# A hybrid decoder layer on 8 cores: x tiles turned one piece later, and two pieces of z moved into the convolution's phase

### What is the reference?

```python
def hybrid_layer(x, conv_state, ssm_state, mem_k, mem_v, ...):
    hn = rmsnorm(x, norm_g)                              # x: 2048 (prompt) rows x 1024
    proj = jnp.einsum('btd,de->bte', hn, w_in)           # w_in: 1024 x 7696
    gm_uv, gm_gate, ssm_z, ssm_xbc, ssm_dt, mem_q, mem_gate = jnp.split(proj, SPLIT_POINTS, axis=-1)
    a_out, v_rows = gmlp_branch(gm_uv, ...);  a_out = a_out * silu(gm_gate)
    b_out, ssm_new, conv_new = mamba2_branch(ssm_z, ssm_xbc, ssm_dt, conv_state, ssm_state, ...)
    c_out = memory_branch(mem_q, mem_gate, mem_k, mem_v)
    mixed = jnp.concatenate([a_out, b_out, c_out], axis=-1)
    return x + jnp.einsum('bte,ed->btd', mixed, w_out), ssm_new, conv_new, v_rows

def mamba2_branch(z, xbc, dt_raw, ...):
    xbc, new_conv = causal_conv(xbc, conv_state, conv_w, conv_b)   # depthwise, width 4, then silu
    dt = softplus(dt_raw + dt_bias);  a = -exp(a_log)
    y, h_new = ssd_scan(xs, dt, a, bm, cm, ssm_state)              # 16 heads x 64, state 128, chunks of 128
    y = (y + d_skip * xs) * silu(z)
    ...
```

### What was edited?

From tile 8 on, the tile is turned behind the piece `MEAN_AT + 4`, where it was `MEAN_AT + 3`; tiles 4 to 7 stay. The pieces (2, 0) and (2, 1) of z are projected behind the pieces 29 and 39 of the convolution. What is left of z is listed in `LATE_Z`, and the insertions between its pieces move on so that as many pieces as before stand ahead of the first of them.

```diff
-    TURN_AT = {t: MEAN_AT[t] + 3 for t in range(4, 19)}
-
-    Z_AT = {18: (0, 0), 20: (1, 0), 22: (0, 1), 24: (1, 1), 31: (0, 2), 34: (1, 2), 41: (0, 3), 44: (1, 3)}
+    TURN_AT = {t: MEAN_AT[t] + (3 if t < 8 else 4) for t in range(4, 19)}
+
+    Z_AT = {18: (0, 0), 20: (1, 0), 22: (0, 1), 24: (1, 1), 31: (0, 2), 34: (1, 2), 41: (0, 3), 44: (1, 3),
+            29: (2, 0), 39: (2, 1)}
+    LATE_Z = [(2, q) for q in range(2, 5)] + [(c, q) for c in range(3, 7) for q in range(5)] + [(7, q) for q in range(3)]
...
-        for c in range(2, 8):
-            for q in range(5 if c < 7 else 3):
-                project("z", c, q, SEVEN)
-                if (c, q) == (2, 4):
-                    cumulated()
-                if (c, q) == (3, 3):
-                    split_rows()
-                if (c, q) == (4, 1):
-                    conv_tails()
+        for c, q in LATE_Z:
+            project("z", c, q, SEVEN)
+            if (c, q) == (3, 1):
+                cumulated()
+            if (c, q) == (3, 4):
+                split_rows()
+            if (c, q) == (4, 3):
+                conv_tails()
...
# ScalarE: the evacuations follow LATE_Z; of its insertions
-                if (c, q) == (2, 1):      # exp and ln of dt
+            if (c, q) == (2, 3):
-                if (c, q) == (3, 1):      # decays, weights
+            if (c, q) == (3, 2):
-                if (c, q) == (4, 0):      # copies of the split rows
+            if (c, q) == (4, 1):
```

More of the change, by code:

```diff
@@ L1938, in scalar_program @@
             evacuate("z", c, 4)
-        for c in range(2, 8):
-            for q in range(5 if c < 7 else 3):
-                evacuate("z", c, q)
-                if (c, q) == (2, 1):
[L1943 to L1948, removed]
-                if (c, q) == (3, 1):
[L1950 to L1954, removed]
-                if (c, q) == (4, 0):
[L1956 to L1960, removed]
@@ new lines, in scalar_program @@
+        for c, q in LATE_Z:
+            evacuate("z", c, q)
+            if (c, q) == (2, 3):
+                ac.wait_ge(*D.at("dt", "abs"))
+                e.activation(tmpA, tmpA, AF.Exp, scale=-1.0).then_inc(*A.mark("step"))
+                after()
+                e.activation(tmpA, tmpA, AF.Ln, bias=1.0).then_inc(*A.mark("dt", "ln1p"))
+                ac.wait_ge(*D.at("dt", "floor"))
+                e.activation(tk[1], tmpB, AF.Ln).then_inc(*A.mark("dt", "lnd"))
+            if (c, q) == (3, 2):
+                ac.wait_ge(*P.at("dt", "aend"))
+                ac.wait_ge(*D.at("dt", "wl"))
+                e.activation(tk[3], bank(ps.of("aend"))[:, 0:272], AF.Exp).then_inc(*A.mark("dt", "dec"))
+                ac.wait_ge(*D.at("dt", "wl"))
+                e.activation(tk[2], tk[2], AF.Exp).then_inc(*A.mark("dt", "w"))
+            if (c, q) == (4, 1):
+                for half in range(2):
+                    ac.wait_ge(*P.at("dt", "T", half))
+                    e.copy(Tr[0:96, half * 1024:(half + 1) * 1024], bank_bf(ps.of("T", half))[0:96, :]).then_inc(*A.mark("dt", "T", half))
+                ac.wait_ge(*P.at("dt", "T", 2))
+                e.copy(Ts[0:96, :], bank_bf(ps.of("T", 2))[0:96, 0:64]).then_inc(*A.mark("dt", "T", 2))
```

### What does the profiler show before the change?

How to read it: one execution, slowest core, us unless ns; L and a number is a source line. 1 busy time by engine, 2 the same in 40 slices (tenths; PEclk the granted TensorE clock), 3 DMA queues, 4 the chain that set the end, 5 groups by cost and what they waited for, 6 DMA issues and landing times.

```text
span 979.1 us, 19186 instructions; the slowest of 8 cores (965.3 to 979.1 us)
## 1 busy us (share of the span) xinstructions
PE 872.1 (89%) x6748; PEld 480.3 (49%) x6856; DVE 578.4 (59%) x984; ACT 513.2 (52%) x882; POOL 161.3 (16%) x192
## 2 busy tenths in 40 slices
PE   2688889898899999999996999999997999999886
PEld 1234445446555555655553445555553454545433
DVE  3579897616676667989886673542543633333232
ACT  3467776637677657877771235556581332323210
POOL 2300002002000301000002133010230143233300
PEclk9899999999999999999997999999998999999999
DMA  9972101729500703030103037943899289999931
GB/s 208 197 95 88 38 17 14 96 35 137 91 2 2 98 2 44 2 44 2 22 2 66 22 55 99 140 72 60 123 160 231 91 181 247 213 231 243 220 121 54
DMA packets 101576, 94.54 MB, mean 97 GB/s; under 512 B 6114, under 2 KB 83714, under 8 KB 101484
## 3 DMA queue, kind: packets, MB, share of 16 engines
q0 software_dynamic: 54832, 43.10, 33.2%
q1 hardware_dynamic: 46652, 50.22, 17.1%
HBM read 116.16 MB, written 20.24 MB: 139 GB/s over the span
## 4 chain that ended last, share of the span: by engine, by line
PE 65%; DMA 14%; DVE 8%; issue 7%; ACT 4%; SPq 1%; POOL 0%; DVEq 0%; ACTq 0%; POOLq 0%
PE pp L745 19%; PE pp L910 11%; PE pp L1158 10%; PE pp L974 5%; DMA o_ssm_s<-ar 4%; DMA ring<-w_in 4%; PE pp L1149 2%; DMA o_ssm_s<-mix 2%; DMA o_mk<-mix 2%; PE pp L876 2%; PE pp L1066 1%; DVE mix L1356 1%; PE pp L922 1%; PE pp L852 1%; PE pp L938 1%
## 5 line engine op out<-in xcount | busy, mean ns | idle before, releaser
L745 PE MATMUL pp<-hn,ring 128*128 128x512 bf16 (+1 forms) x1085 | 226.1, 358 | 17.1 <-DMA ring<-w_in 10.8
L745 PEld LDWEIGHTS pp<-hn,ring 128*128 128x128 bf16 x1120 | 96.8, 99 | 119.2 <-issue 23.9
L910 PE MATMUL pp<-hn,ring 128*128 128x512 bf16 (+1 forms) x621 | 122.0, 340 | 6.7 <-DVE mix L1545 2.0
L1356 DVE SCALAR_TENSOR_TENSOR mix<-pp,ar,mix 128x509 f32<-128x509 f32 (+1 forms) x144 | 97.8, 741 | 26.4 <-ACT mix L1855 25.8
L1158 PE MATMUL pp<-hn,mix 128*128 128x512 bf16 (+1 forms) x413 | 95.6, 380 | 0.4
L1712 DVE TENSOR_TENSOR ar<-pp,ar 128x512 f32<-128x512 f32 (+1 forms) x34 | 23.2, 692 | 116.8 <-PE pp L1158 98.7
L575 POOL TENSOR_TENSOR ar<-ar 128x1 f32<-128x1 f32 (+1 forms) x53 | 37.5, 707 | 322.0 <-DVE ar L1719 139.8
L910 PEld LDWEIGHTS pp<-hn,ring 128*128 128x128 bf16 x640 | 53.2, 97 | 60.3 <-issue 8.0
L1158 PE MATMUL pp<-ring,mix 128*128 128x512 bf16 (+1 forms) x281 | 72.4, 401 | 7.2 <-DVE mix L1821 3.6
L1158 PEld LDWEIGHTS pp<-hn,mix 128*128 128x128 bf16 (+1 forms) x420 | 41.6, 99 | 49.8 <-issue 1.1
L974 PE MATMUL pp<-ring,hn 128*128 128x512 bf16 (+1 forms) x272 | 62.6, 388 | 0.0
(11 more groups left out here) (301 smaller groups left out, 1600.2 us busy)
## 6 DMA issues: line engine op xcount, KB each, us to landing
ring<-w_in POOLq DMA_DIRECT2D x27, 512.0 KB, 11.0
ar<-x_p SPq DMA_DIRECT2D x20, 512.0 KB, 8.8
ar<-ck POOLq DMA_DIRECT2D x16, 512.0 KB, 6.7
ar<-cv POOLq DMA_DIRECT2D x16, 512.0 KB, 9.4
y_p<-ar SPq DMA_DIRECT2D x16, 512.0 KB, 5.9
mix<-x_p SPq DMA_DIRECT2D x12, 512.0 KB, 8.0
ar<-st_ssm SPq DMA_DIRECT2D x22, 256.0 KB, 6.7
o_ssm_s<-ar SPq DMA_DIRECT2D x22, 256.0 KB, 7.7
```

The source lines that it names most:

```text
L745: ins = e.matmul(bank(b)[:, 0:n], w[:, k, (c % 2) * 128:(c % 2) * 128 + 128], hnT[:, k, lo:lo + n], start=k == 0, stop=k == 7)
L910: ins = e.matmul(bank(b)[:, 0:n], w[:, k, (c % 2) * 128:(c % 2) * 128 + 128], hnT[:, k, lo:lo + n], start=k == 0, stop=k == 7)
L1356: e.scalar_tensor_tensor(to, row[:, 0:509 + kk] if q == 0 else row[:, kk:kk + 509], cwc[:, c, 1 + kk:2 + kk], to, ALU.mult, ALU.add).then_ ...
```

### How long did it take before?

| | |
|---|---|
| time, median of 3 | 980.28 us (977.78 to 981.6) |
| profiled execution: its own time / span of its slowest core (core 6) | 980.76 us / 979.1 us |
| spans of the eight cores | 965.3 to 979.1 us |
| TensorE (PE) busy | 872.1 us, 89% of the span |
| VectorE (DVE) / ScalarE (ACT) busy | 578.4 us / 513.2 us |
| chain that ended last | TensorE 65%, DMA 14%, VectorE 8%, issue 7%, ScalarE 4% |

### What did the forecast say?

It took TensorE and VectorE to pace each other in the convolution's phase. Some 6 us won by the end of z, between 3.5 and about 8, less half a microsecond, made about 5 us: 975 us, range 970.5 to 980.

### What happened to the run time?

Run time went down by 0.54%.

The changed kernel takes 975.77 us (median of 20 runs), the kernel before 981.43 us (median of 20 runs beside them). The ratio is 0.9946, with a 95% interval of 0.9928 to 0.9964: 5.3 us faster (0.0054 x 981.43). Some runs were slow, one of these 20 among them (1056.4 us, with the granted clock of one die down to 0.86 to 0.87), and the ratios and mean clocks of this text leave such runs out. A gain worked out from a ratio so differs a little from the difference of the two medians. The profiled execution took 975.02 us; its slowest core was core 1 with a span of 973.5 us. Lines of the changed kernel stand one or two further down: the turns are L723 (L721 before), the pieces L747 (L745), the cumulated sums L786 (L784), the taps L1357 (L1356).

The account below looks back on a forecast made before the run.

Parts of the forecast that it names:

- Nearly every turn's wait is shorter than the piece of 1.8 us: TensorE at the turns, 60 to 166 us: most of 8.9 us of waits go, about 8 us, if TensorE paces the phase.
- If VectorE paces the phase: Convolution's phase: its length stays, z's two moved pieces fill gaps, and 3.5 us are won.
- TensorE and VectorE pace each other: From 80 to 140 us neither engine is full: TensorE is busy 55.4 us of sixty, VectorE 55.3 us.
- The wait for the cumulated sums stays at 2.7 us or grows by a microsecond: TensorE ahead of the cumulated sums: five pieces stand ahead before and after, so the 2.7 us stay or grow a microsecond.
- About 6 us at the end of z: Gain by the end of z: some 6 us, taken between 3.5 us (VectorE paces) and about 8 us (TensorE paces).
- Half a microsecond is given back behind: Scan and all behind it move up as a whole; half a microsecond goes to stores and loads that fall differently.
- The strongest way to the other side: z's pieces delay the convolution's by 3.5 us, the sums' wait grows as much, the scan loses too: 983 us; slower overall 0.06.

### Why was the prediction right?

The main cause: with the turns of tiles 8 to 18 one piece later, TensorE no longer stands behind VectorE's scaling at each of them. Its waits there fell from 8.9 us to 1.4 us, and TensorE's idle time in the convolution's phase from 8.9 us to 2.8 us (phase less busy time, median of the eight cores). With the later turns alone the work ahead of the scan took 3.5 us less (153.8 us, from 157.3), with z's two pieces alone 1.2 us less (156.1 us), and with both 5.2 us less (152.1 us). The whole program won 5.3 us, to 975.77 us.

Point by point:

- *Nearly every turn's wait is shorter than the piece of 1.8 us that is put ahead of it, so most of the 8.9 us go, if TensorE paces the phase.* Right. (A piece takes 1.7 us: the row of 31 matmuls from which the 1.8 us came is four pieces of 8, with one record missing.) 1.4 us stayed, and 1.3 us came back as a wait for banks of PSUM, since TensorE now runs further ahead and VectorE's taps have still to read them. That is 6.2 us of waits gone.
- *If VectorE paces the phase, its length stays, z's two pieces fill gaps, and 3.5 us are won.* This step, the lower end of the forecast's sum, failed. With the pieces moved and the turns left, six of the eight waits stayed (6.9 us of 8.9), the phase grew by 1.2 us, and 1.2 us were won ahead of the scan, not 3.5. Each piece, 1.7 us long, took away one wait of 1.0 to 1.1 us, that of the turn next behind it, and lengthened the phase by the rest. The clock took a share too: behind the cumulated sums it was at 1.2 GHz for 6.4 to 7.2 us on six of the eight cores, where it was 3.4 us on most before, at a cost of up to 1.9 us. On a core where it was 3.1 us the move won 2.6 us. So the 3.5 us were no floor, and the later turns carry the larger part of the gain.
- *TensorE and VectorE pace each other.* Right. With one of three taps cut to 64 columns VectorE's work in the phase fell by 16.4 us, from 92.9 to 76.5 us, but the phase by 4.8 us only: 5.0 of the 8.9 us at the turns went. In the three largest of the waits that stayed (3.4 of 3.9 us) the reciprocal root that the scaling needs had been ready on GpSimd for 1.4 to 2.0 us, and the scaling stood behind the taps of one more piece, which had themselves waited 0.6 to 1.1 us for ScalarE's first pass. The Trainium skill, "TensorE: Matmul & The Clock Gate", part "Architectural detail: the array is 16× 32×32, not 1× 128×128", says that VectorE and ScalarE take their instructions strictly first in, first out. The traces agree with it: the scaling, its root ready before, starts only behind those taps, and 5.0 us of waits went when a tap was cut.
- *The wait for the cumulated sums stays at 2.7 us or grows by a microsecond.* Right: it grew to 3.2 us, as TensorE came to the sums 3.0 us sooner, with the same number of z's pieces ahead of them, and what they wait for on VectorE only 2.5 us sooner.
- *About 6 us at the end of z.* 5.2 us were measured. The term that is missing from the sum is TensorE's clock. Behind the wait for the sums it falls to 1.2 GHz: for some 3.4 us on seven of eight cores in the kernel before, for 6.4 to 7.2 us on six of eight in the changed one, which takes back 1.5 to 1.9 us. On a typical core the whole account is: 6.3 us less waiting ahead of the scan (8.9 us in the convolution's phase, 2.7 at the sums and 1.2 behind them, now 2.8, 3.2 and 0.5), 1.9 us lost to the clock, and 0.8 us that no wait and no clock explains; whichever kernel has z's two pieces moved shows these 0.8 us, and their cause stays open. The loss to the clock was shown by putting the sums two pieces of z later in the changed kernel: the wait ahead of them went, the granted clock stayed at 1.00 on seven of eight cores, and the work ahead of the scan took 147.1 us where it took 152.1. Waits account for 1.6 us of these 5.0, and the clock for about 3.4.
- *Half a microsecond is given back behind.* Not shown: the scan takes 270.6 us where it took 270.2, and what follows scatters by more than that from core to core.

So the time came out at the forecast partly by luck. The 6 us were a middle between 3.5 and 8 us and not a count, the 3.5 us were wrong as the lower end, and the clock, 1.9 us, wasn't in the sum at all. What carried it was the count of the waits at the turns, to each of which the change gives a piece of slack.

The strongest way to the other side, that z's pieces starve VectorE's taps and the wait for the sums grows by 3.5 us, didn't happen: VectorE's wait for ScalarE in the phase fell from 10.4 to 4.5 us in the changed kernel, and with z's pieces moved alone it stayed at 9.7 us and the wait for the sums at 2.7 us.

### What carries over to other kernels?

An engine that works through a written order stops at each instruction whose input isn't ready, even where the engine that makes the input keeps up on average. Compare each such wait with the length of one piece of the engine's own work, and put the waiting instruction one piece later when the wait is shorter. Work moved into a phase "with gaps" shortened only the next wait behind it here, so price it gap by gap. And when a wait on TensorE of two to three microseconds is left, read the granted clock behind it: the clock can cost as much again as the wait.

### What did the runs show of the hardware?

- TensorE's granted clock fell behind waits of 2.7 us (before), 3.3 us (later turns alone) and 3.2 us (changed), each followed by a few float32 matmuls, on all eight cores each time. It stayed at 1.00 behind a wait of 1.8 us (one tap cut short) on all eight, and behind one of 2.1 us (the sums two pieces later) on seven of eight. Two cores, one of the kernel before and one with z's pieces alone, show it falling in the convolution's phase too, behind a turn's wait of 2.05 us, while another core waited 2.2 us there without a fall. The Trainium skill, "TensorE: Matmul & The Clock Gate", part "Part 1: The HAM clock gate", names two levels, 1.2 and 2.4 GHz; the trace agrees, with a mean of 0.50 over 5 us as the lowest row.
- How long the low clock lasts isn't set by the wait alone. In the changed kernel all cores waited 3.2 us, and the stretch behind the sums took 39.7 to 40.4 us on six cores and 38.8 us on two; the low clock lasted 6.4 to 7.2 us on the six and 3.1 us on the two. The longer kind was on one core of eight in the kernel before (2.7 us of waiting), on three with the later turns alone (3.3 us) and on six with z's pieces alone (2.7 us): it goes with the moved pieces of z more than with the length of the wait. Why stays open.
- The profiled execution is no exception in this. The granted clock, averaged over whole spans, all cores and all runs, is 0.9732 and 0.9728 in two sets of the kernel before, 0.9724 with the later turns alone, 0.9715 with z's pieces alone, 0.9709 in the changed kernel and 0.9736 with the sums two pieces later, with a standard error of 0.0003 to 0.0005 each.
- The stretch ahead of the scan repeats from core to core within 0.3 us where the low clock lasts as long (157.3 to 157.4 us on six cores of the kernel before, 155.9 to 156.1 us on six with z's pieces alone), while spans of the same execution differ by 15 us (958.3 to 973.5 us). A change of 1 us, which the time of the whole program doesn't resolve (0.9966 to 1.0013 for z's pieces alone), can be read from such a stretch.
